# Joined gate and up products over both halves of the input, with the modulation rows moved to the down product

## The edit

From the third group on, a block's high weights meet both halves of the input in one matmul of 512 columns, which fills one PSUM bank: high with high on the left, high with low on the right. The low weights then meet the high input, and are added on the left. The two gate tiles use banks 4 and 5, the two up tiles banks 6 and 7. ScalarE copies the left halves out, VectorE adds the right halves, and then SiLU, product and splitting go on as before. The high and low halves of the input become one tensor. The modulation rows leave this loop: two rows are now dealt beside each unit of the down product, from its first unit on, and the first two rows are loaded before the loop.

```diff
+def wide_products(pe, out, stationary, both, start, stop):
+    sh, sl = stationary
+    pe.matmul(out, sh, both, start=start, stop=False, skip_group_check=True)
+    return pe.matmul(out[:, 0:T], sl, both[:, 0, :], start=False, stop=stop, skip_group_check=True)
...
-        hh = sb("hh", [P, KD, T], dt=F32R)
-        hl = sb("hl", [P, KD, T], dt=F32R)
+        h_both = sb("h_both", [P, 2, KD, T], dt=F32R)
+        hh, hl = h_both[:, 0, :, :], h_both[:, 1, :, :]
...  (class Residual)
             def sync(self, sp):
                 for i in range(self.n):
                     self.w.sync(sp, [i])
+                    if self.beside is not None:
+                        mods, rows = self.beside
+                        mods.sync(sp, rows(i))
...
             def unit(self, dve, i):
                 self.w.vector(dve, i)
+                if self.beside is not None:
+                    mods, rows = self.beside
+                    mods.vector(dve, rows(i))
...  (feed_forward)
-            def rows(i, u):
-                return min(max(3 * (i - 2) + min(u, 2) + 1, 0), IN_SWIGLU)
+            def rows(i):
+                return min(2 * i + 2, IN_SWIGLU)
+            down.beside = (mods, rows)
...  (sync)
+                    mods.sync(sp, 0)
                     for i in range(w.n):
                         w.sync(sp, [i])
-                        mods.sync(sp, rows(i // 4, i % 4))
...  (tensor)
-                    for j in range(EARLY, KF):
-                        prod.tensor(pe, h, j, None, entry.late if j == EARLY else None)
+                    for i in range(early_groups, KF // 2):
+                        for part, summed_ in enumerate((gate_summed, up_summed)):
+                            if i > early_groups:
+                                pe.wait_ge(summed_.sem, summed_.base + i - early_groups)
+                            for m in range(2):
+                                high_, low_ = w.arrived(pe, 4 * i + 2 * part + m)
+                                for k in range(KD):
...
+                                    ins = wide_products(pe, ps[:, 4 + 2 * part + m, :],
+                                                        (high_[:, k * P:(k + 1) * P], low_[:, k * P:(k + 1) * P]),
+                                                        h_both[:, :, k, :], k == 0, k == KD - 1)
+                                ins.then_inc(ring.unit_done.sem, 1)
...  (scalar)
-                    mods.scalar(act)
-                    for i in range(EARLY // 2, KF // 2):
+                    for i in range(early_groups, KF // 2):
+                        n = i - early_groups
                         w.scalar(act, 4 * i)
-                        acc = prod.wait(act, 2 * i)
+                        act.wait_ge(*w.done(4 * i + 1))
...
-                        act.activation(buf(i), acc, ACT.Silu).then_inc(prod.read(2 * i), 1)
-                        for u in range(1, 4):
-                            w.scalar(act, 4 * i + u)
-                        prod.after_read(act, 2 * i + 1)
+                        tell(act.copy(tiles_of(buf(i)), ps[:, 4:6, 0:T]), gate_copied)
+                        w.scalar(act, 4 * i + 1)
+                        act.wait_ge(gate_summed.sem, gate_summed.base + n + 1)
+                        tell(act.activation(buf(i), buf(i), ACT.Silu), silu_of_gate)
+                        w.scalar(act, 4 * i + 2)
+                        act.wait_ge(*w.done(4 * i + 3))
...
+                        tell(act.copy(up_of(i), ps[:, 6:8, 0:T]), up_copied)
+                        w.scalar(act, 4 * i + 3)
+                        act.wait_ge(both_multiplied.sem, both_multiplied.base + n + 1)
                         tell(act.copy(flat(fh[:, 2 * i:2 * i + 2, :]), buf(i)), to_dve)
+                    mods.scalar(act)
...  (vector)
-                        for u in range(3):
-                            w.vector(dve, 4 * i + u)
-                            mods.vector(dve, rows(i, u))
-                        acc = prod.wait(dve, 2 * i + 1)
-                        prod.after_read(dve, 2 * i)
-                        dve.tensor_tensor(buf(i), buf(i), acc, ALU.mult).then_inc(prod.read(2 * i + 1), 1)
+                        w.vector(dve, 4 * i)
+                        dve.wait_ge(gate_copied.sem, gate_copied.base + n + 1)
+                        tell(dve.tensor_tensor(tiles_of(buf(i)), tiles_of(buf(i)), ps[:, 4:6, T:2 * T], ALU.add), gate_summed)
+                        w.vector(dve, 4 * i + 1)
+                        w.vector(dve, 4 * i + 2)
+                        dve.wait_ge(up_copied.sem, up_copied.base + n + 1)
+                        tell(dve.tensor_tensor(up_of(i), up_of(i), ps[:, 6:8, T:2 * T], ALU.add), up_summed)
...
+                        tell(dve.tensor_tensor(tiles_of(buf(i)), tiles_of(buf(i)), up_of(i), ALU.mult), both_multiplied)
                         w.vector(dve, 4 * i + 3)
                         low_part(dve, i)
```

More of the change, by code:

```diff
@@ L795, in __init__ @@
                 self.prod = Product(self.w, 0, KD, kt, banks)
-                self.ready, self.idle = None, 0
+                self.ready, self.idle, self.beside = None, 0, None
             def sync(self, sp):
@@ L2133, in hidden_ready @@
             pe.wait_ge(to_act.sem, to_act.base + i + 1)
+        gate_copied, gate_summed, up_copied, up_summed = (
+            signal(n) for n in ("gate_copied", "gate_summed", "up_copied", "up_summed"))
+        both_multiplied, silu_of_gate = signal("gate_times_up"), signal("silu_of_gate")
         def feed_forward(mix, turns, out, w, prod, mods, down, entry, entry2, proj):
@@ L2144, in feed_forward @@
             projected = proj.take(EARLY) if proj is not None else None
-            def rows(i, u):
-                return min(max(3 * (i - 2) + min(u, 2) + 1, 0), IN_SWIGLU)
+            early_groups = EARLY // 2
+            up_of = lambda i: entry.staged[:, i % 2, :, :]
+            tiles_of = lambda a: a.rearrange("p (m t) -> p m t", m=2)
+            def rows(i):
+                return min(2 * i + 2, IN_SWIGLU)
+            down.beside = (mods, rows)
             with new_stage() as block:
@@ L2166, in _ @@
                     entry.tensor(pe, out, lambda pe, j, x, only, ready: prod.tensor(pe, x, j, only, ready))
-                    for j in range(EARLY, KF):
-                        prod.tensor(pe, h, j, None, entry.late if j == EARLY else None)
+                    for i in range(early_groups, KF // 2):
[5 more added lines that the diff above has]
+                                for k in range(KD):
+                                    if i == early_groups and part == 0 and k % 2 == 0:
+                                        entry.late(pe, k // 2)
+                                    ins = wide_products(pe, ps[:, 4 + 2 * part + m, :],
+                                                        (high_[:, k * P:(k + 1) * P], low_[:, k * P:(k + 1) * P]),
+                                                        h_both[:, :, k, :], k == 0, k == KD - 1)
+                                ins.then_inc(ring.unit_done.sem, 1)
                     if proj is not None:
@@ L2202, in _ @@
                     entry.scalar(act, out, early)
-                    mods.scalar(act)
-                    for i in range(EARLY // 2, KF // 2):
+                    for i in range(early_groups, KF // 2):
+                        n = i - early_groups
                         w.scalar(act, 4 * i)
-                        acc = prod.wait(act, 2 * i)
+                        act.wait_ge(*w.done(4 * i + 1))
                         if i >= 4:
                             act.wait_ge(to_act.sem, to_act.base + i - 3)
-                        act.activation(buf(i), acc, ACT.Silu).then_inc(prod.read(2 * i), 1)
-                        for u in range(1, 4):
-                            w.scalar(act, 4 * i + u)
-                        prod.after_read(act, 2 * i + 1)
+                        tell(act.copy(tiles_of(buf(i)), ps[:, 4:6, 0:T]), gate_copied)
[4 more added lines that the diff above has]
+                        act.wait_ge(*w.done(4 * i + 3))
+                        if n >= 2:
+                            act.wait_ge(both_multiplied.sem, both_multiplied.base + n - 1)
+                        tell(act.copy(up_of(i), ps[:, 6:8, 0:T]), up_copied)
+                        w.scalar(act, 4 * i + 3)
+                        act.wait_ge(both_multiplied.sem, both_multiplied.base + n + 1)
                         tell(act.copy(flat(fh[:, 2 * i:2 * i + 2, :]), buf(i)), to_dve)
+                    mods.scalar(act)
                     if proj is not None:
@@ L2252, in _ @@
                     entry.vector(dve, out, early)
-                    for i in range(EARLY // 2, KF // 2):
-                        for u in range(3):
-                            w.vector(dve, 4 * i + u)
-                            mods.vector(dve, rows(i, u))
-                        acc = prod.wait(dve, 2 * i + 1)
-                        prod.after_read(dve, 2 * i)
```

(17 more changed lines are left out.)

## The program it belongs to

```python
def swiglu(h, w_gate, w_up, w_down):            # h: 256 x 1024, hidden width 2816
    return (jax.nn.silu(h @ w_gate) * (h @ w_up)) @ w_down

for l in range(DEPTH):                           # DEPTH = 2
    ...
    h = rmsnorm(x, norm2_g[l])
    x = x + swiglu(h, w_ffn_gate[l], w_ffn_up[l], w_ffn_down[l])

c_act = jax.nn.silu(c)                           # second network, needed after both layers
mod = c_act @ ada_w[layer] + ada_b[layer]
```

## The kernel as it stood

| | |
|---|---|
| median of 3 runs | 2078.76 us |
| the profiled execution: its time / its span | 2070.91 / 2069.1 us |
| TensorE busy | 1986.2 us (96%) |
| VectorE busy | 1446.2 us (70%) |
| ScalarE busy | 1035.8 us (50%) |
| DMA, mean over the span | 179 GB/s |
| mean granted TensorE clock | 0.986 |

### Profiler output for the unedited kernel

The page is one execution under the profiler, slowest core; times in us unless marked ns, Lnnn a source line. Parts: engine busy times, 40 slices in busy tenths (PEclk is TensorE's granted clock), DMA queues, the critical chain, the costliest instruction groups (busy, mean ns, idle before and its releaser), DMA issues.

```text
span 2069.1 us, 40471 instructions
## 1 busy us (share of the span) xinstructions
PE 1986.2 (96%) x17190; PEld 1942.8 (94%) x17190; DVE 1446.2 (70%) x2389; ACT 1035.8 (50%) x1480; POOL 8.7 (0%) x17
## 2 busy tenths in 40 slices
PE   7899999999989999999999899999899999999998
PEld 7899999999989899999999889999889999999998
DVE  5867777787578777768756757777759775665554
ACT  5754554544375555545444454444366664444443
POOL 0000000000000000000000000000000000000000
PEclk9999999999999999999999999999999999999999
DMA  6433533697544343348865236788725423365552
GB/s 208 132 114 103 194 113 132 216 321 260 182 143 133 124 158 118 124 173 285 305 203 191 92 109 227 292 310 295 287 90 174 154 94 111 122 202 187 192 193 93
DMA packets 101844, 370.18 MB, mean 179 GB/s; under 512 B 11552, under 2 KB 11936, under 8 KB 101536
## 3 DMA queue, kind: packets, MB, share of 16 engines
q1 hardware_dynamic: 100368, 363.38, 51.7%
q10 hardware_dynamic: 1296, 4.21, 0.6%
HBM read 366.50 MB, written 1.05 MB: 178 GB/s over the span
## 4 chain that ended last, share of the span: by engine, by line
PE 57%; DVE 22%; DMA 9%; ACT 7%; issue 5%; SPq 0%; ACTq 0%; DVEq 0%
PE ps L378 15%; PE ps L380 15%; PE ps L379 15%; DVE low L315 7%; DMA ada_rows<-in_ada 5%; DMA raw<-in_stream 4%; ACT high L312 3%; DVE ada_rows L2107 3%; PE ps L609 1%; DVE sq L3058 1%; PE ps L658 1%; PE ps L2039 1%; PE ps L1599 1%; PE ps L3143 1%; PE ps L912 1%
## 5 line engine op out<-in xcount | busy, mean ns | idle before, releaser
L315 DVE TENSOR_TENSOR low<-raw,high 128x1024 fp32r<-128x1024 f32 x590 | 717.6, 1221 | 368.5 <-ACT high L312 367.5
L378 PE MATMUL ps<-hh,high 128*128 128x256 f32 x2832 | 803.6, 284 | 23.2 <-DVE low L315 16.0
L312 ACT CAST high<-raw 128x1024 fp32r<-128x1024 f32 x590 | 612.7, 1047 | 423.9 <-PE ps L380 324.1
L379 PE MATMUL ps<-hh,low 128*128 128x256 f32 x2832 | 788.4, 278 | 0.0
L380 PE MATMUL ps<-hl,high 128*128 128x256 f32 x2832 | 788.2, 278 | 0.0
L378 PEld LDWEIGHTS ps<-hh,high 128*128 128x128 f32 x2832 | 535.5, 189 | 32.7 <-issue 17.6
L379 PEld LDWEIGHTS ps<-hh,low 128*128 128x128 f32 x2832 | 535.6, 189 | 1.2 <-issue 0.5
L380 PEld LDWEIGHTS ps<-hl,high 128*128 128x128 f32 x2832 | 535.7, 189 | 0.0
L378 PE MATMUL ps<-ffn_high,high 128*128 128x256 f32 x672 | 192.1, 286 | 4.2 <-DVE ffn_low L2126 4.2
L379 PE MATMUL ps<-ffn_high,low 128*128 128x256 f32 x672 | 189.3, 282 | 0.0
L380 PE MATMUL ps<-ffn_low,high 128*128 128x256 f32 x672 | 189.2, 281 | 0.0
(11 more groups left out here) (468 smaller groups left out, 2816.6 us busy)
## 6 DMA issues: line engine op xcount, KB each, us to landing
raw<-in_stream SPq DMA_DIRECT2D x590, 512.0 KB, 4.2
ada_rows<-in_ada SPq DMA_DIRECT2D x96, 512.0 KB, 5.4
c_act<-in_c SPq DMA_DIRECT2D x3, 512.0 KB, 4.3
bias<-in_bias ACTq DMA_DIRECT2D x1, 1536.0 KB, 8.7
xT<-in_xT SPq DMA_DIRECT2D x4, 256.0 KB, 5.6
out<-xT SPq DMA_DIRECT2D x4, 256.0 KB, 2.1
par<-in_par ACTq DMA_DIRECT2D x1, 842.0 KB, 11.2
hybrid_const<-in_const ACTq DMA_DIRECT2D x1, 800.0 KB, 5.9
```

The costliest lines, as they stand in the source:

```text
L312: return act.copy(self.high[:, slot, :], self.raw[:, slot, :])
L315: return dve.tensor_tensor(self.low[:, slot, :], self.raw[:, slot, :], self.high[:, slot, :].bitcast(F32), ALU.subtract)
L378: pe.matmul(out, sh, mh, start=start, stop=False, **more)
L379: pe.matmul(out, sl, mh, start=False, stop=False, **more)
```

## Expected

The prediction took TensorE to set the time around the change, with VectorE's wait for rows holding it back in the down product. Sum: 2079 - 6 + 49 = 2122 us, 8 times in 10 between 2092 and 2148.

## On the chip

New time over old: 1.0309, so slower.

The kernel takes 2144.64 us after the change (3 runs, 2140.37 to 2146.22) against 2078.76 us: the ratio is 1.0309, 95% interval 1.029 to 1.0327, so it became 66 us slower. The profiled execution has a span of 2144.4 us, 75.3 us over the one before, with a mean granted clock of 0.971 against 0.986.

What follows compares the result with a forecast made beforehand.

Steps and rivals of the forecast that it cites:

- The main cause: In the down product, two modulation rows beside each first unit take about 5.6 us, against 2.8 us of TensorE a unit.
- The step of two rows: In the down product, a row reload of 4.4 us and a use of 1.2 us make about 5.6 us.
- TensorE's loss: In the down product, unit 15 released at 66.6 us, due at 42: some 25 us lost in each of two layers.
- The joined matmul: In the gate and up loop, joining two of three matmuls saves 10 ns x 576, 6 us gained.
- The sum: Whole kernel: 2079 us, less 6 gained in the gate and up loop, plus 49 lost in the down products, 2122 us.

## Review

### Why the prediction was right, and where it was not

**The main cause.** The two modulation rows beside each down unit are multiplied out of two buffers, and a buffer is reloaded only after its use. A use and a reload take 5.6 us, TensorE takes 2.8 us for the unit, and the splits of weights that TensorE needs stand behind the rows in VectorE's order. This was forecast, and it is what the runs show: with the rows moved and the products not joined the kernel took 2136.0 us; with the moved rows in four buffers 2093.27 us; with the two first rows used in place of all others 2089.9 us; without rows 2078.79 us; as changed 2144.64 us. Some 51 us of the 66 us lie in the two buffers (2144.6 - 2093.3).

**The step of two rows** was put at 5.6 us, from a reload of 4.4 us and a use of 1.2 us. The trace has 5.6 to 5.8 us between steps and a median of 4.5 us from issue to landing, over all row loads of the run. The forecast left out VectorE's other work at the end of a quarter of the output, where a step took 7.2 us.

**TensorE's loss** was put at 25 us a layer: the twelfth step of two rows was to end 66.6 us into the down product and release unit 15 (counted from 0), due at 42 us. Measured: 32.9 us in the first layer and 32.6 in the second. In the first, the last late split let TensorE go on 75.7 us into the product, 9.1 us later than forecast: the first step began 6.0 us into the product in place of 3.8 (505.13 - 499.17); the eleven steps from there to the last one took 64.8 us in place of 61.6, because two of them hold the end of a quarter (7.2 and 7.3 us); and the last one took 4.9 us in place of 1.2 (569.96 to 574.85), because its second row was waited for too and the split came behind it. The unit released was the next one, 16, which begins at 46.1 us in the kernel before, so 29.6 us of the loss come from VectorE's pace. The mis-sized term is thus this chain of steps, 75.7 us long and not 66.6.

The other 3.3 us were left out of the forecast: after the last late split TensorE ran at a lower clock (4.9 us in the second layer). Over the whole product of the first layer its matmuls took 10.7 us longer, and it sat idle for 22.3 us, which adds up to the same 33 us. But the 10.7 us are not all a cost of the clock: until the last late split VectorE waited for rows and not for TensorE, so a faster TensorE would only have waited longer. That reading rests on VectorE's waits in the trace; no run held the clock up with the waits in place.

The clock fell after waits: after one of 5.6 us that ended at 529.38 TensorE was granted half its clock, 1.2 GHz in place of 2.4 GHz (busy times by stretch of the changed kernel, the clock is the third number from the end):

```profile
529.40:532.40 3.00, 3.00 (x14) 3.00 (x15) 3.00 (x5) 1.43 (x2) 0.00 (x0) 0.50 0.67 197
```

The length of one wait does not decide it in these traces. In the second layer no wait was over 3.2 us, and the mean granted clock of the product was 0.84, lower than the 0.88 of the first. With four buffers, where the waits of the first layer were as many but shorter (8.4 us in 8, the longest 3.4 us), it was 1.00 there. The Trainium skill, "TensorE: Matmul & The Clock Gate", section "What's actually happening", states that "the default state is throttled, and activity releases the throttle". This trace agrees, with 0.50 after the gap and 1.00 in the gapless product before.

**The joined matmul** was to save 10 ns a block, 6 us in all. This step was wrong, in sign too. A joined block takes 0.353 us (11.30 us between the same instructions of two groups of 32 blocks), and three matmuls took 0.340 us in the loop before (10.88 us). The estimate took 107 ns of the 117 ns between matmuls for columns and the rest for a start that a longer matmul would pay once. The 117 ns were read from VectorE's starts, 11.23 us apart; TensorE's own starts give 113 ns (10.88 us for 96 matmuls). And the 512 columns took 233 ns (the mean of 240), while two matmuls of 256 took 227 ns (2 x 113.3). The loop became 3.3 us longer in the first layer (99.2 to 102.5 us) and 1.1 us in the second (101.4 to 102.5 us), and in both 3.8 us longer than in the run that kept three matmuls and moved the rows. In the time, the joined products without rows are 0.05 to 0.26% slower than the kernel before.

The Trainium skill, "TensorE: Matmul & The Clock Gate", section "Wait — 56ns, not 53.3ns?", gives N / 2.4 GHz + 2.5 ns between starts, so 215.7 ns for 512 columns. Here the measurement differs and decides: 233 ns, on float32 operands rounded for the fast product.

**The sum.** Predicted 2122 us, measured 2144.6 us, in the range of 2092 to 2148 us but near its end. In the two traces the loss is 75.3 us, 32 us more than the 43 us forecast (49 - 6). The down products account for 16.5 us of that (32.9 + 32.6 against 49), about half VectorE's slower chain and half the clock after it (3.3 + 4.9). The joined products account for 10.4 us (6 us forecast as gained, 3.3 + 1.1 us lost). Some 5 us lie elsewhere and were not traced. The traces are also 9 us further apart than the medians (75 against 66 us). Both terms missed in the same direction, and the range was wide enough to hold the measured time all the same.

**Not settled:** why the joined block runs at 117.8 ns for 256 columns (a third of 0.353 us), while three separate matmuls run at 113.3 ns each in the loop and at 116.7 ns in the down product of the kernel before. No run took that apart.

### What to carry to other kernels

Before side work is moved beside a stage, hold one cycle of its buffer (use, plus issue to landing) against the time that the stage gives it; busy shares and bandwidth looked harmless here, and a third and fourth buffer were worth 51 us. An engine that works in order passes on every wait of the side work to the work that the bottleneck needs. The loss is then read from when the last late input is released against when it was due (75.7 against 46.1 us here), and not from the idle time alone (22.3 us): a TensorE at half its clock fills part of the wait, and adds to the loss where nothing holds it back any more. Fewer, longer matmuls are a gain only if the rows show that the start is what is paid for.

### What the runs showed of the hardware

- After a wait of 5.6 us TensorE was granted 0.50 of its clock, but no single wait's length decided it: with no wait over 3.2 us the mean clock of the second layer's down product was 0.84, and with four row buffers and a wait of 3.4 us the first layer's was 1.00.
- In the first layer's down product the slower matmuls took 10.7 us more beside 22.3 us of idle time; by VectorE's waits, only the 3.3 us behind the last late split were lost to the clock.
- A matmul of 512 columns on rounded float32 took 0.233 us from start to start, a following one of 256 columns 0.120 us: nothing is saved by joining. Matmuls of 256 columns alone ran at 0.113 us in the loop before and at 0.117 us in the down product.
- With four row buffers in place of two the DMA moved 310 GB/s beside the rows of the down product, in place of 244 to 257, though a row's median landing time grew from 4.5 to 6.2 us.
